# Dividing each sequence of a hybrid decoder layer at tile 19, with one program for the even cores and one for the odd

### Which function is being tuned?

```python
h = rms_norm(x, norm1_w) * (1 + scale1) + shift1          # shift, scale, gate = silu(c) @ w_ada
gq, gk, gv, gz, ga, gb, sq, sk, sv = split(h @ w_in)      # 1024 -> 2832
gq, gk, gv = silu(causal_conv4(gq | gk | gv))             # 8 heads of 64
# gated delta rule in chunks of 64: triangular solve in a chunk, then
def step(S, inp):
    v_new = u_c - w_c @ S
    o = qd_c @ S + qk_c @ v_new
    S = S * dec_c + kd_c.T @ v_new
    return S, o
o_g = rms_norm(o) * silu(gz)
o_s = sliding_window_attention(sq, sk, sv)                # window 128, 8 query heads, 2 kv heads
x = x + gate1 * (concat(o_g, o_s) @ w_out)
h2 = rms_norm(x, norm2_w) * (1 + scale2) + shift2
x = x + gate2 * ((silu(h2 @ w_gate) * (h2 @ w_up)) @ w_down)   # 1024 -> 2816 -> 1024
```

### Which lines change?

`HEAD_TILES = 19` divides each sequence. Each engine reads the core's number and branches: an even core runs a program of 0 state-only and 19 whole tiles, an odd one a program of 19 state-only tiles and 13 whole ones. The flag, the flip and the inputs `xp` and `xo` are gone; each core gets its sequence's whole `x`. As 19 is odd, a pair of the odd cores' tiles (18 and 19) holds one of each kind and is projected in full, and the even cores' last pair holds one tile, 128 columns wide. The feed-forward groups have 4, 4, 4, 4, 3 tiles on even cores and 4, 3, 3, 3 on odd ones. The even cores' first projection waits for 1,536 columns of `w_in` (before: 1,056), their gate columns for the other 1,296, and `w_ada` tiles 4 to 11 come behind these. `oT` is laid out by tile, and the buffers of `w_ada` lie elsewhere in it. The scratch space for DMA descriptors is set to 8192 bytes per partition, and the arena grows by as much.

```diff
+SEQ_TILES = 32
+HEAD_TILES = 19
...
+class Part:
+    def __init__(self, ns, nf, places, out_places, ada_at, wkv_loads, wrest_loads):
...
+        self.ns, self.nf, self.nt = ns, nf, ns + nf
+        self.np = (self.nt + 1) // 2
+        self.fp = ns // 2
...
+        groups = -(-nf // 4)
+        self.sizes = [nf // groups + (1 if g < nf % groups else 0) for g in range(groups)]
...
+    def width(self, p):
+        return 256 if 2 * p + 1 < self.nt else 128
...
+HEAD = Part(0, HEAD_TILES, PLACE_HEAD, OUT_HEAD, {4: 0.20, 5: 0.55, 6: 0.90, 7: 1.25, 8: 1.60, 9: 1.95, 10: 2.30, 11: 2.65}, 8, 8)
+TAIL = Part(HEAD_TILES, SEQ_TILES - HEAD_TILES, PLACE_TAIL, OUT_TAIL, {4: -0.90, 5: -0.80, 6: 1.10, 7: 1.20, 8: 3.10, 9: 3.20, 10: 5.10, 11: 5.20}, 9, 24)
...
-    full = p >= 8
-    if 0 <= p < NPAIR:
+    full = p >= part.fp
+    if 0 <= p < part.np:
...
-        if t >= 16:
+        if t >= part.ns:
             add("QK", t)
...
-    nc = bass.Bass("TRN2", target_bir_lowering=False)
+    nc = bass.Bass("TRN2", target_bir_lowering=False, dynamic_dma_scratch_size=8192)
...
-    ARENA_COLS = 53200
+    ARENA_COLS = 55248
...
+            if part.ns == 0:
+                for kc in range(8):
+                    e.dma_start(out=win3[:, kc, 0:1536], in_=win_v[:, kc, 0:1536]).then_inc(l_wkv, 16)
+                e.dma_start(out=abias[:], in_=abias_d).then_inc(l_abias, 16)
+                for kc in range(8):
+                    e.dma_start(out=win3[:, kc, 1536:2832], in_=win_v[:, kc, 1536:2832]).then_inc(l_wrest, 16)
+                for ci in range(4, 12):
+                    load_wa(ci)
+            else:
...
                     for kc in range(8):
-                        ins = mm(pt[:, 0:256], win3[:, kc, c0:c0 + 128], hT3[n % 2][:, kc, :], kc == 0, kc == 7)
+                        ins = mm(pt[:, 0:w], win3[:, kc, c0:c0 + 128], hT3[n % 2][:, kc, 0:w], kc == 0, kc == 7)
...
+                            ins = e.matmul(v3(pt[:, 0:size * 128], size), lhsT=blocks[k][:, kc, :], rhs=oT4[:, t0:t0 + size, kc, :], start=kc == 0, stop=kc == 7)
...
+        head, tail_part = Order(HEAD), Order(TAIL)
+
+        def by_core(engine, program):
+            def whole(e):
+                number = nc.partition_id(engines=[engine])
+                with e.If((number & 1) == 0):
+                    program(e, head)
+                with e.Else():
+                    program(e, tail_part)
+            return whole
```

More of the change, by code:

```diff
@@ L13 @@
 D = 1024
-T_HALF = 2048
 PROJ = 2832
@@ L68, with first_key_block, slot_steps @@
 }
-OUT_PLACE = {
[4 rows of a table removed]
-}
-def slot_steps(n):
+PLACE_TAIL = {
[12 rows of a table added]
+    ('ored',): (None, None, 0.0360, 0.2456), ('osq',): (None, None, -0.0404, -0.1218), ('p1', 1): (0.0191, -0.0930, -0.0059, -0.2895),
[15 rows of a table added]
+}
+OUT_HEAD = {
[4 rows of a table added]
+}
+OUT_TAIL = {
[4 rows of a table added]
+}
+class Part:
+    def __init__(self, ns, nf, places, out_places, ada_at, wkv_loads, wrest_loads):
+        self.places, self.out_places = places, out_places
+        self.ns, self.nf, self.nt = ns, nf, ns + nf
+        self.np = (self.nt + 1) // 2
+        self.fp = ns // 2
+        self.ada_at = ada_at
+        self.wkv_loads, self.wrest_loads = wkv_loads, wrest_loads
+        groups = -(-nf // 4)
+        self.sizes = [nf // groups + (1 if g < nf % groups else 0) for g in range(groups)]
+        self.firsts = [sum(self.sizes[:g]) for g in range(groups)]
+    def width(self, p):
+        return 256 if 2 * p + 1 < self.nt else 128
+    def first_key_block(self, b):
+        return 1 if self.ns == 0 and b == 0 else 0
+HEAD = Part(0, HEAD_TILES, PLACE_HEAD, OUT_HEAD, {4: 0.20, 5: 0.55, 6: 0.90, 7: 1.25, 8: 1.60, 9: 1.95, 10: 2.30, 11: 2.65}, 8, 8)
+TAIL = Part(HEAD_TILES, SEQ_TILES - HEAD_TILES, PLACE_TAIL, OUT_TAIL, {4: -0.90, 5: -0.80, 6: 1.10, 7: 1.20, 8: 3.10, 9: 3.20, 10: 5.10, 11: 5.20}, 9, 24)
+def slot_steps(part, n):
     odd = n % 2 == 1
     out = []
+    whole = n >= 2 * part.fp - 3
     def add(*step):
-        out.append((n + PLACE[(step[0],) + step[2:]][(0 if odd else 1) + (2 if n >= 13 else 0)], n, len(out), step))
-    late = lambda a, b: a if odd else b
+        out.append((n + part.places[(step[0],) + step[2:]][(0 if odd else 1) + (2 if whole else 0)], n, len(out), step))
     t = n + 5
-    if 0 <= t < NTILE:
+    if 0 <= t < part.nt:
         add("nq", t)
@@ L153, in slot_steps @@
     t = n + 3
-    if 15 <= t < NTILE:
-        b = t - 16
+    if max(0, part.ns - 1) <= t < part.nt:
+        b = t - part.ns
         sw = [("sw1", b), ("sw2", b), ("sw3", b), ("sw4", b), ("sw5", b)]
@@ L158, in slot_steps @@
             for kvh in range(2):
-                sw += [("sc", b, kvh, 0), ("sc", b, kvh, 1), ("pv", b, kvh)]
+                sw += [("sc", b, kvh, kb) for kb in range(part.first_key_block(b), 2)]
+                sw.append(("pv", b, kvh))
             sw.append(("soT", b))
@@ L163, in slot_steps, with mixing_steps @@
     return out
-def phase_a_steps():
+def mixing_steps(part):
     placed = []
[L168 to L172, removed]
+    for n in range(-5, part.nt + 2):
+        placed += slot_steps(part, n)
+    for kind, places in part.out_places.items():
+        placed += [(at, part.nt - 2, 0, (kind, t)) for t, at in enumerate(places)]
     for ci in range(4, 12):
-        at = out.index(("sm5", (ci - 4) // 2)) if ci % 2 == 0 else out.index(("pj", (ci - 4) // 2 + 1, 7))
-        out.insert(at + 1, ("ada", ci))
-    return out
+        placed.append((part.ada_at[ci], 0, 0, ("ada", ci)))
+    return [p[3] for p in sorted(placed)]
 def psum_uses(step):
     st, n = step[0], step[1] if len(step) > 1 else None
-    if st in ("nT", "pj", "pq", "cv", "z", "ab", "sm1", "sm4", "ada", "sw5", "sc", "soT"):
+    if st in ("nT", "pj", "cv", "z", "ab", "sm1", "sm4", "ada", "sw5", "sc", "soT"):
         return [(st, "d")]
@@ L198, in psum_uses, with psum_plan @@
     return []
-def psum_plan(steps):
+def psum_plan(part, steps):
     rings = {"l": [0], "c": [1], "r": [2, 3], "d": [4, 5, 6, 7]}
@@ L222, in psum_plan @@
     turn["g"] = turn["f"] = 0
-    for tg in range(4):
+    for tg, size in enumerate(part.sizes):
         for fc in range(NFC):
@@ L226, in psum_plan @@
             take("g", ("fu", tg, fc))
-        for tt in range(4):
+        for tt in range(size):
             for half in range(2):
@@ L519, in sync_program @@
                         fold = 0
-                elif s[0] == "nx" and s[1] + 2 < NTILE:
+                elif s[0] == "nx" and s[1] + 2 < part.nt:
                     load_x(s[1] + 2)
@@ L539, in sync_program @@
                 e.wait_ge(st_wob[i], 16 * 4)
-            for key in (("swkv", 15), ("ab", 15), latest("z", 15, range(4)), latest("cv", 15, range(12))):
+            for key in (("swkv", part.nf - 1), ("ab", part.np - 1), latest("z", part.np - 1, range(4)), latest("cv", part.np - 1, range(12))):
                 b, j = plan[key]
@@ L554, in load_xb @@
                     e.wait_ge(st_x1[t % 4], 16 * (t // 4))
-                e.dma_start(out=xb[t % 4], in_=xo[t * 128:(t + 1) * 128, :]).then_inc(l_xb[t % 4], 16)
+                e.dma_start(out=xb[t % 4], in_=x_d[(part.ns + t) * 128:(part.ns + t + 1) * 128, :]).then_inc(l_xb[t % 4], 16)
             for t in range(3):
                 load_xb(t)
-            for t in range(16):
+            for t in range(part.nf):
                 b, j = plan[("wo1", t)]
@@ L562, in sync_program @@
                 e.dma_start(out=x1_d[t * 128:(t + 1) * 128, :], in_=xb[t % 4]).then_inc(st_x1[t % 4], 16)
-                if t + 3 < 16:
+                if t + 3 < part.nf:
                     load_xb(t + 3)
             for i in range(4):
-                e.wait_ge(st_x1[i], 16 * 4)
-            e.wait_ge(s_xs2, 16)
+                e.wait_ge(st_x1[i], 16 * len(range(i, part.nf, 4)))
+            e.wait_ge(s_xs2, part.nf)
             def load_xf(t):
@@ L574, in sync_program, with pool_program @@
             load_xf(1)
-            for t in range(16):
+            for t in range(part.nf):
                 e.wait_ge(s_y, 2 * t + 2)
                 e.dma_start(out=y[t * 128:(t + 1) * 128, :], in_=xt[t % 2][:]).then_inc(st_y, 16)
-                if t + 2 < 16:
+                if t + 2 < part.nf:
                     load_xf(t + 2)
-            e.wait_ge(st_y, 16 * 16)
-        def pool_program(e):
+            e.wait_ge(st_y, 16 * part.nf)
+        def pool_program(e, o):
+            part, steps, plan, rank, latest, last_nT = o.part, o.steps, o.plan, o.rank, o.latest, o.last_nT
             def load_wa(ci):
-                if ci >= 3:
-                    b, j = plan[("ada", ci - 3)]
+                if wa_before[ci] is not None:
+                    b, j = plan[("ada", wa_before[ci])]
                     e.wait_ge(full_[b], j + 1)
-                e.dma_start(out=wa[ci % 3][:, :], in_=wada_d[ci]).then_inc(l_wa[ci % 3], 16)
```

(69 more changed lines are left out.)

259 lines of the change are left out of this document (129 added, 130 removed), and 39 rows, old and new, of tables (OUT_HEAD, OUT_PLACE, OUT_TAIL, PLACE_TAIL).

### Where does the old version spend its time?

The page is one execution under the profiler, slowest core; times in us unless marked ns, Lnnn a source line. Parts: engine busy times, 40 slices in busy tenths (PEclk is TensorE's granted clock), DMA queues, the critical chain, the costliest instruction groups (busy, mean ns, idle before and its releaser), DMA issues.

```text
span 1485.2 us, 46847 instructions; the slowest of 8 cores (1468.2 to 1485.2 us)
## 1 busy us (share of the span) xinstructions
PE 1314.3 (88%) x18239; PEld 828.2 (56%) x18345; DVE 749.0 (50%) x1635; ACT 605.0 (41%) x1509; POOL 80.0 (5%) x125
## 2 busy tenths in 40 slices
PE   3178898899999999989999976888999999999998
PEld 1156566666676777767777754544444444444443
DVE  2325575776656667676676675684122222222222
ACT  0255444545566766757667541365110110110110
POOL 3011001210000000000000011002300000000000
PEclk9598898889899999999999985899999999999999
DMA  9996332320000000000000057369922003003002
GB/s 142 193 162 107 70 72 73 116 88 31 18 17 31 17 17 31 17 18 17 18 17 3 3 130 144 119 210 215 175 49 100 1 0 114 1 1 113 1 1 85
DMA packets 37073, 101.62 MB, mean 68 GB/s; under 512 B 6656, under 2 KB 9984, under 8 KB 35200
## 3 DMA queue, kind: packets, MB, share of 16 engines
q0 software_dynamic: 17168, 36.37, 15.5%
q1 hardware_dynamic: 19696, 62.25, 13.0%
HBM read 115.04 MB, written 19.92 MB: 91 GB/s over the span
## 4 chain that ended last, share of the span: by engine, by line
PE 78%; issue 7%; DVE 6%; DMA 4%; ACT 4%; SPq 1%; DVEq 0%; ACTq 0%
PE ps L944 21%; PE ps L712 11%; PE ps L954 10%; PE ps L729 5%; PE ps L914 4%; PE ps L800 3%; PE ps L816 3%; PE ps L814 3%; PE ps L769 2%; DMA arena<-sel 2%; PE ps L873 2%; ACT arena L994 1%; DVE arena L1283 1%; PE ps L852 1%; PE ps L839 1%
## 5 line engine op out<-in xcount | busy, mean ns | idle before, releaser
L944 PE MATMUL ps<-arena 128*128 128x512 bf16 x1380 | 305.1, 381 | 2.0 <-issue 0.5
L944 PEld LDWEIGHTS ps<-arena 128*128 128x128 bf16 x1408 | 138.2, 98 | 168.1 <-issue 3.5
L712 PE MATMUL ps<-arena 128*128 128x256 bf16 x1536 | 208.2, 288 | 17.4 <-ACT arena L994 11.4
L1108 ACT ACTIVATE arena<-ps 128x512 f32<-128x512 f32 x88 | 52.5, 597 | 361.6 <-PE ps L944 361.6
L1409 DVE TENSOR_TENSOR arena<-arena,ps 128x512 bf16<-128x512 f32 x88 | 60.5, 688 | 243.5 <-PE ps L944 243.5
L712 PEld LDWEIGHTS ps<-arena 128*128 128x128 bf16 x1536 | 149.4, 103 | 47.2 <-issue 19.8
L954 PE MATMUL ps<-arena 128*128 128x512 bf16 x690 | 151.9, 379 | 0.7
L1283 DVE TENSOR_TENSOR arena<-arena,ps 128x512 bf16<-128x512 bf16 x128 | 87.5, 684 | 65.3 <-PE ps L816 64.7
L954 PEld LDWEIGHTS ps<-arena 128*128 128x128 bf16 x704 | 68.8, 98 | 83.1
L816 PE MATMUL ps<-arena 64*64 64x32 bf16 x2560 | 101.2, 183 | 4.3 <-issue 1.9
L814 PE MATMUL ps<-arena 64*64 64x32 bf16 x2048 | 87.3, 183 | 15.3 <-DVE arena L1274 8.1
(11 more groups left out here) (181 smaller groups left out, 1848.3 us busy)
## 6 DMA issues: line engine op xcount, KB each, us to landing
arena<-xo SPq DMA_DIRECT2D x32, 512.0 KB, 4.2
arena<-w_ada POOLq DMA_DIRECT2D x12, 1024.0 KB, 17.0
arena<-xp SPq DMA_DIRECT2D x16, 512.0 KB, 5.2
x_rows<-arena SPq DMA_DIRECT2D x16, 512.0 KB, 4.7
arena<-x_rows SPq DMA_DIRECT2D x16, 512.0 KB, 3.4
y<-arena SPq DMA_DIRECT2D x16, 512.0 KB, 2.7
arena<-w_gate POOLq DMA_DIRECT2D x22, 256.0 KB, 12.6
arena<-w_up POOLq DMA_DIRECT2D x22, 256.0 KB, 12.7
```

The costliest lines, as they stand in the source:

```text
L712: ins = mm(pt[:, 0:256], win3[:, kc, c0:c0 + 128], hT3[n % 2][:, kc, :], kc == 0, kc == 7)
L944: ins = e.matmul(pt[:, :], lhsT=blocks[k][:, kc, :], rhs=h2T3[:, kc, t0:t0 + 512], start=kc == 0, stop=kc == 7)
```

### How long did it take before?

| | before |
|---|---|
| median of 3 runs | 1486.67 us |
| lowest, highest run | 1481.35, 1570.74 us |
| span of the profiled execution (its own time) | 1485.2 us |
| spans of the 8 cores in it | 1468.2 to 1485.2 us |
| TensorE busy | 1314.3 us, 88% |
| VectorE, ScalarE, GpSimd busy | 749.0, 605.0, 80.0 us |
| chain that ended last: TensorE, issue, VectorE, DMA | 78%, 7%, 6%, 4% |

### What happened to the run time?

The kernel now needs 4.7% less time.

| | before | after |
|---|---|---|
| median | 1485.75 us | 1417.2 us |
| lowest run | 1481.35 us | 1410.91 us |
| even cores, profiled run | 1471.9 to 1485.2 us | 1389.0 to 1392.2 us |
| odd cores, profiled run | 1468.2 to 1481.1 us | 1398.3 to 1413.2 us |

In some executions of either kernel the cores of one die show a lower clock and take some per cent longer; the ratios and the means over several executions leave these out. The ratio is 0.9533, with a 95% interval of 0.9497 to 0.9569: faster. The forecast was 1378 us, in a range of 1345 to 1420. The odd cores end last, where the forecast had the even ones. Over several executions the odd cores average 1403.6 us and the even ones 1391.5; before, the odd ones averaged 1475.4. First the spans and mean granted clocks of all cores after the change.

What follows compares the result with a forecast made beforehand. TensorE sets the pace and the slower of two programs is the time: even cores 120 + 702 + 547 + 10 = 1379 us, odd cores near 1359 us. Predicted 1378 us, range 1345 to 1420.

Steps and rivals of the forecast that it cites:

- the price of a tile: TensorE time per tile: state-only 21 us, whole-tile mixing 29.8, output projection 6.1, feed-forward 28.8; one tile moved over costs 64.7 us.
- the first gate projection: Start of the even cores' whole-tile mixing: near 120 us, behind all of w_in at 0.08 to 0.12 MB/us.
- the 10 us allowed: Even cores: the eight late w_ada tiles, 1 MB each, may hold TensorE for another 10 us.
- the forecast's terms: Even cores: 120 us to first gate projection, 702 mixing (619 plus 3 x 35.9, less about 25), 547 feed-forward, 10 w_ada.
- this sum: Odd cores: 1485 + 3 x 21 - 3 x 64.7 = 1354, plus about 5, near 1359 us.
- 5 for a half pair: Odd cores: about 5 us for the query and gate columns of the half pair that tile 19 forces.
- the price of a projection: Output projection of a whole tile: 97.5 / 16 = 6.1 us, an upper bound, as the stage also drains the mixing.
- The rival: Even cores wait about 160 us for w_in and w_ada, then mix 19 tiles at 35 us, reduced clock: 1514 us; slower 0.02.

### Why the time fell inside the forecast's range, and why the reason for the slowest core did not hold

**Main cause of the measured outcome.** Before, the even cores of a pair computed states that they threw away, and both cores did 16 whole tiles. With the division at tile 19, the even core does 19 whole tiles and no other work, the odd one 19 state-only and 13 whole ones. That alone is the gain: with two programs but the division at 16, and the old places on the odd cores, the kernel took 1484.66 us, a ratio of 0.998 to before, while the even cores were idle from 1193 us on. Moving three tiles brought the time to 1417.2 us (0.953).

**How good the forecast was.** It said 1378 us, in a range of 1345 to 1420, and had the even cores end last. Measured were 1417.2 us, 3 us inside the range, by the odd cores. The way and the size of the gain came out (69 of 108 us), but what took the other 39 us is in no step of the forecast, so that the range held is luck.

**Right: the price of a tile, apart from its output projection.** The forecast gave a whole tile 29.8 us of mixing and 28.8 of feed-forward; measured after the change, 30.0 and 29.1. From the division at 16 to that at 19 the even cores grew from a mean of 1193.0 to 1390.8 us, 65.9 us a tile, where the forecast had 64.7. In this the last stretch, from the last tile's decay step to the feed-forward part, has 8.4 us a tile (126.6 to 151.7 us), where the forecast had 6.1 for an output projection.

**Nearly right: the even cores.** Forecast 1379 us, measured 1389 to 1392. Two misses of opposite sign are in it. The forecast let the first gate projection start at 120 us, behind all of w_in; this had landed by 84 us. It had read the first 77 us of the kernel before as the time that 6.2 MB of weights take, 0.08 MB per us. But there TensorE's first input projection began at 69.5 us, behind VectorE and ScalarE (25.3 and 5.1 us), no engine had a wait for w_in, and the queue had loads behind those 6.2 MB in flight by then. Nor did the late w_ada tiles hold TensorE for the 10 us allowed: it waited for w_ada four times, 21.8 us in all, where the kernel before has four such waits and 24.7 us. So the last tile's decay step came at 690 us, where the forecast's terms put it at 704 (120 + 702 + 10, less 128 for the last stretch: 110 for 16 projections and 6 for each of three more). That stretch took 151.7 us instead. Of these 24 us, 17 are what even distances between the projections cost at 16 tiles (109.2 us with the old uneven places on the odd core, 126.6 on the even one); the rest is the three tiles at 8.4 instead of 6.

**Wrong: the odd cores.** Forecast 1359 us, measured 1398.3 to 1413.2, a mean of 1402.8. The step that failed is this sum, 1485 + 3 x 21 - 3 x 64.7 + 5: the time before, three state-only tiles more, three whole ones fewer, and 5 for a half pair. It moved tiles at the old averages and took for granted that the order of the steps stayed what it was. The diff also set two tables of places anew, and the prediction names neither:

- The eight late w_ada steps stood side by side in pairs instead of one at a time. The first six state-only tiles then took 151 us instead of 125. With these steps alone put back, they took 122 us, the granted clock there rose from 0.82 to 0.96, and the odd cores' mean fell from 1402.8 to 1381.1 (over several executions, from 1403.6 to 1378.3). Two holes go with the pairs. While ScalarE evicted 16 pieces, TensorE had 1.2 us of work in 5, where one w_ada step had made it 2.0 (before) or 3.2 (put back). And 20 us later TensorE waited 6.3 us for VectorE, which held the second result of a pair until the first was stored. Right behind this second hole the clock was 0.53, and some 10 us behind it TensorE ran at half clock, 1.2 GHz, for 15 us in which it was as busy as before. The Trainium skill, "TensorE: Matmul & The Clock Gate", Part 1, has it that "the default state is throttled, and activity releases the throttle". The first hole agrees with it: the clock was 0.50 there, and 1.00 from 105 us on after 5 us of unbroken work. The stretch from 130 to 145 us does not show it so simply: the clock was 0.55 with TensorE busy for 14.1 of 15 us, and 1.00 in the kernel before at 13.8. How the pairs lead to that stretch stays open.
- The output projections stood at even distances over the last tiles' solve, where the kernel before had an uneven pattern. 13 of them took 117 to 123 us from the last decay step to the feed-forward part, where 16 had taken 110. With the w_ada steps put back and 13 of the old 16 places as well, the stretch was 102.5 us, and the odd cores' mean 1355.8 (1360.6 over several executions): 18 us less than with the w_ada steps alone. Those 13 places also begin later than the even ones. In the kernel divided at tile 16, the two patterns, begun at the same place, stood side by side in one run: 109.2 and 126.6 us, with 93.5 and 93.7 us of TensorE work.

With both tables as before, the odd cores came to 1360.6 us on average, next to the 1359 of the sum. Two errors cancel in that. The sum starts from 1485, the time of the slowest core, where the odd cores' mean was 1475.4. And the price of a projection was too high: 6.1 us was the whole stretch divided by 16, called an upper bound but used as the price, and three fewer of them took 7 us off the stretch, 2.3 each instead of 6.1, which makes 11 us. From the division at 16 to that at 19, with the old tables in both, the odd cores gained 113.5 us (1474.1 to 1360.6), where the sum has 126.

A first idea of why the even distances cost, that each tile's transposes came too soon behind its projection and waited 13.3 us in all for VectorE, fell: with all that follows a projection placed 1.6 times as far behind it, the stretch stayed at 121.7 us. Which of the chain's steps a projection at an even place holds up was not taken apart further; shown is that the places do it, at equal work.

**The rival** in the forecast, 1514 us by weights that hold up the even cores and by a slow clock, had its conditions at the wrong core: the weights were there at 84 us, and core 0 mixed four tiles in 120 us at a clock of 0.99. The low clock came on the odd cores.

**What is left.** The time as measured was the odd cores' (up to 1413.2). With the tables put back it is the even cores' that sets it: 1398.3 us, by even cores at 1385.2 to 1398.7, of which the evenly placed last stretch is a part. An uneven pattern for these was not tried.

### What carries over to other kernels?

When work moves between cores by a new division, price the moved work from the stage it is in, but then read the order tables of the diff as a change of their own: here the moved tiles gave 126 us on paper, and two tables took back 43 us on the cores that ended last (1403.6 to 1360.6). A table of places that fits the holes of a dependent chain is not replaced by even spacing: at 16 tiles this cost 17 us. Two steps that share a buffer cost a wait when they stand side by side, 6.3 us here. And a small independent step may be what keeps TensorE's clock up in a thin stage; look at who filled the hole before moving it.

### What did the runs show of the hardware?

Six state-only tiles' matmuls (2209 and 2222 of them) were busy for 126.8 us at a granted clock of 0.82, and for 108.9 us at 0.95: 17.9 of the 26 us lost went with the clock, the idle time was 8.

Being busy did not by itself bring the full clock. From 130 to 145 us TensorE was busy for 14.1 us at a clock of 0.55 on core 3 after the change, and for 13.8 us at 1.00 before it.

Taking work away lowered the clock. With an eighth of the output projection's matmuls, TensorE was busy for 52 of 91 us, and the mean granted clock of the stretch was 0.52, where it had been 0.85 at 87 of 122 us.

The narrower feed-forward groups of the odd cores lost nothing. In the chain of waits of core 3 after the change, merged by line, line 1004 is the gate and up projections and line 1014 the down projection, first of a group of four tiles, then of one of three. The gate and up matmuls have 512 columns in the first and 384 in the second; the down ones have 512 in both.

```profile
1035.30 78.20 PE ps L1004 x352
1113.50 37.99 PE ps L1014 x176
1151.49 57.20 PE ps L1004 x352
1208.69 28.49 PE ps L1014 x132
```

That is 29.0 us a tile in the group of four and 28.6 in that of three. 57.20 us / 352 is 162.5 ns for 384 columns, and 37.99 us / 176 is 215.9 ns for 512. The Trainium skill, "TensorE: Matmul & The Clock Gate", "Back-to-back issue gap", has N / 2.4 + 2.5 ns for the isolated gap of one matmul at full clock, that is 162.5 and 215.8 ns; the trace agrees with both. The same section has about 131 ns at 512 columns for a stream of weight loads and matmuls; this stream took 215.9 ns, and the measurement decides.
